# The two heads of a pair alternate in the attention scores

### What does this kernel compute?

```python
# 8 heads of 64 channels, z = q.k / sqrt(64); 1040 tokens
z = jnp.einsum('bqhd,bkhd->bhqk', qi, k).astype(jnp.float32) * scale
log_beta = jax.nn.log_sigmoid(z)
log_1m_beta = jnp.where(mask, jax.nn.log_sigmoid(-z), 0.0)
rev = lax.cumsum(log_1m_beta, axis=3, reverse=True)
excl = jnp.concatenate([rev[..., 1:], jnp.zeros_like(rev[..., :1])], axis=-1)
w = jnp.where(mask, jnp.exp(log_beta + excl), 0.0)
return jnp.einsum('bhqk,bkhd->bqhd', w.astype(v.dtype), v)
```

### Which lines change?

The loop over heads goes inside the loop over passes, inside the loop over groups. Bank and count follow the new order: score number 2g + e takes bank (2g + e) mod 3, and the sigmoids come in that order too. The scan of a head still waits for the sigmoid of its own last group; its code is not changed, its count is.

```diff
         def z_count(p, e, g):
-            return 6 * p + 3 * e + g + 1
+            return 6 * p + 2 * g + e + 1
+
+        def z_bank(e, g):
+            return Z_BANKS[(2 * g + e) % 3]
...
-                for e in range(2):
-                    for g, (c0, n) in enumerate(GROUPS):
+                for g, (c0, n) in enumerate(GROUPS):
+                    for e in range(2):
                         act.wait_ge(z_ready, z_count(p, e, g))
-                        act.activation(gates[:, e, c0:c0 + n], ps[:, Z_BANKS[g], 0:n], ACT.Sigmoid,
+                        act.activation(gates[:, e, c0:c0 + n], ps[:, z_bank(e, g), 0:n], ACT.Sigmoid,
                                        scale=-SCALE).then_inc(z_evac, 1)
...
-                for e in range(2):
-                    rows = slice(DH * e, DH * e + DH)
-                    for g, (c0, cols) in enumerate(GROUPS):
-                        before = z_count(p, e, g) - 3
-                        if before > 0:
-                            pe.wait_ge(z_evac, before)
-                        elif g == 2:
-                            pe.wait_ge(unit_evac, FIRST + 1)
-                        for s, m in PASSES:
-                            last = pe.matmul(ps[:, Z_BANKS[g], 0:cols], q[s][rows, p, :], keys[m][rows, c0:c0 + cols],
+                rows = [slice(DH * e, DH * e + DH) for e in range(2)]
+                for g, (c0, cols) in enumerate(GROUPS):
+                    before = z_count(p, 1, g) - 3
+                    if before > 0:
+                        pe.wait_ge(z_evac, before)
+                    if p == 0 and g == 1:
+                        pe.wait_ge(unit_evac, FIRST + 1)
+                    for s, m in PASSES:
+                        for e in range(2):
+                            last = pe.matmul(ps[:, z_bank(e, g), 0:cols], q[s][rows[e], p, :], keys[m][rows[e], c0:c0 + cols],
                                              start=(s == m == 0), stop=(s == 1))
-                        last.then_inc(z_ready, 1)
+                            if s == 1:
+                                last.then_inc(z_ready, 1)
```

### Where does the old version spend its time?

How to read it: one execution, slowest core, us unless ns; L and a number is a source line. 1 busy time by engine, 2 the same in 40 slices (tenths; PEclk the granted TensorE clock), 3 DMA queues, 4 the chain that set the end, 5 groups by cost and what they waited for, 6 DMA issues and landing times.

```text
span 325.0 us, 4309 instructions; the slowest of 8 cores (322.1 to 325.1 us)
## 1 busy us (share of the span) xinstructions
PE 285.7 (88%) x1569; PEld 250.9 (77%) x1569; DVE 235.8 (73%) x284; ACT 154.1 (47%) x237; POOL 148.8 (46%) x105
## 2 busy tenths in 40 slices
PE   7799997799679968999999999987888898888982
PEld 2799987799669967999999988765766677666761
DVE  1105889986886898559354876479889988899853
ACT  1022585554112301450145579665755577555732
POOL 2010159754990495213220467976443664436631
PEclk9598899999797997999999999999999999999998
DMA  6999999695020100201020059999999999997001
GB/s 135 287 340 317 308 302 248 213 272 208 0 68 0 67 0 0 67 1 42 24 65 2 0 172 284 323 324 352 332 323 305 337 318 342 321 334 266 2 0 65
DMA packets 17668, 59.85 MB, mean 184 GB/s; under 512 B 1888, under 2 KB 3040, under 8 KB 17648
## 3 DMA queue, kind: packets, MB, share of 16 engines
q1 hardware_dynamic: 17648, 59.58, 57.9%
HBM read 59.05 MB, written 0.52 MB: 183 GB/s over the span
## 4 chain that ended last, share of the span: by engine, by line
DVE 34%; PE 30%; ACT 11%; issue 11%; DMA 6%; POOL 6%; SPq 1%; POOLq 0%; ACTq 0%; DVEq 0%
PE ps L984 10%; DVE late L725 9%; DVE early L725 6%; DVE conv L719 6%; PE ps L937 6%; DVE gates L795 4%; ACT late L528 4%; DMA xn_ring<-window 4%; PE ps L1040 3%; ACT early L528 3%; DMA raw<-weights 2%; POOL late L472 2%; PE ps L1025 2%; PE ps L1057 2%; DVE gates L799 2%
## 5 line engine op out<-in xcount | busy, mean ns | idle before, releaser
L984 PE MATMUL ps<-ht_hi,early 128*128 128x346 f32 (+1 forms) x288 | 76.0, 338 | 0.0
L984 PEld LDWEIGHTS ps<-ht_hi,early 128*128 128x128 f32 x288 | 53.0, 197 | 0.9 <-issue 0.6
L984 PE MATMUL ps<-ht_lo,early 128*128 128x346 f32 (+1 forms) x144 | 47.7, 331 | 0.0
L719 DVE SCALAR_TENSOR_TENSOR conv<-u,par,conv 128x128 f32<-128x128 f32 x68 | 36.5, 598 | 0.0
L937 PE MATMUL ps<-x_own_t,raw 128*128 128x158 f32 (+1 forms) x192 | 29.8, 323 | 3.1 <-DMA raw<-weights 3.1
L937 PEld LDWEIGHTS ps<-x_own_t,raw 128*128 128x128 f32 x192 | 28.9, 218 | 4.5 <-DMA raw<-weights 4.5
L467 POOL TENSOR_TENSOR gates<-gates 128x1039 f32<-128x1039 f32 x4 | 15.4, 3849 | 36.8 <-DVE gates L795 36.8
L725 DVE TENSOR_TENSOR early<-raw,early 128x1024 fp32r<-128x1024 f32 x18 | 27.1, 1515 | 6.0 <-ACT early L528 6.0
L1115 PE MATMUL ps<-late,h_hi 128*128 128x512 f32 x96 | 31.0, 405 | 0.2 <-DVE h_lo L857 0.2
L725 DVE TENSOR_TENSOR late<-raw,late 128x1024 fp32r<-128x1024 f32 x14 | 27.5, 1972 | 4.4 <-ACT late L528 4.3
L984 PEld LDWEIGHTS ps<-ht_lo,early 128*128 128x128 f32 x144 | 28.5, 198 | 0.0
(11 more groups left out here) (147 smaller groups left out, 656.9 us busy)
## 6 DMA issues: line engine op xcount, KB each, us to landing
raw<-weights SPq DMA_DIRECT2D x55, 512.0 KB, 12.7
raw_v<-weights SPq DMA_DIRECT2D x13, 512.0 KB, 16.3
raw_w<-weights SPq DMA_DIRECT2D x9, 512.0 KB, 17.4
xt_raw<-window_t SPq DMA_DIRECT2D x8, 520.0 KB, 11.0
raw_floor<-weights SPq DMA_DIRECT2D x8, 512.0 KB, 17.4
xn_ring<-window SPq DMA_DIRECT2D x7, 512.0 KB, 8.0
raw_q<-weights SPq DMA_DIRECT2D x4, 512.0 KB, 17.4
raw_u<-weights SPq DMA_DIRECT2D x4, 512.0 KB, 18.0
```

Of the source, the lines that this page charges most:

```text
L719: dve.scalar_tensor_tensor(out=conv[:, c, :], in0=u[:, c, i:i + P], scalar=conv_w[:, c, HALO - i:HALO - i + 1], in1=conv[:, c, :], op0=ALU ...
L984: last = pe.matmul(ps[:, unit_bank(i), 0:cols], w[s][:, k, :], ht[m][:, k, c0:c0 + cols], start=(k == 0 and s == m == 0), stop=(k == KD - ...
```

### How fast was the old version?

| | us |
|---|---|
| time, median of 3 runs | 326.96 (326.93 to 328.07) |
| span of the profiled execution, page's core | 325.0 (eight cores: 322.1 to 325.1) |
| PE busy | 285.7 (88%) |
| DVE busy | 235.8 (73%) |
| ACT busy | 154.1 (47%) |
| POOL busy | 148.8 (46%) |

### What was predicted before the run?

The scores were taken as bound by a relay of PE products, ACT sigmoids and DVE scans. 3 x 1.9 = 5.7 us plus about 0.5 for pair 3 gave 6.2 us, waits perhaps absorbing a little: 332.8 us, range 330.0 to 335.3.

### What happened to the run time?

New time over old: 1.017, so slower.

The changed kernel took 332.69 us (331.33 to 333.6, 4 runs) beside 326.94 us for the kernel before on the same chip: a ratio of 1.017, interval 1.0136 to 1.0204, or 5.75 us slower. In some executions of any of these kernels the cores of one die show a lower granted clock and take longer; all ratios and intervals here leave those out, while the times are medians of all executions. The profiled execution's span on its slowest core, core 3, was 330.5 us.

A forecast was written before the change was run, and what follows sets the result against it.

The forecast's parts named there:

- the start of the scan sets the time of pairs 0 to 2: At the scores, the chain of waits runs through the scans, so when the first scan can start counts: 5.7 us.
- the order of sigmoids and the three banks both delay it: Head 0's third sigmoid becomes fifth of six, and later column groups wait for sigmoids to free banks: scan 1.9 us later.
- The size of the delay: In pairs 0 to 2 the scan starts about 4.1 us after the first product, 1.9 later; without overlap 2.4 later.
- three rounds of products and a sigmoid: Before head 0's scan: 0.85 + 0.46, then twice 0.87 + 0.46, with 0.05 per handover, about 4.1 us.
- The first round: First column group of a pair's scores: about 0.85 us from its start to its first sigmoid, then 0.46.
- The second and third: Later column groups of a pair's scores, each waiting for a freed bank: 0.87 us, then 0.46 each.
- Two neighbouring products, one of each head: Products in different row halves were expected to overlap on PE, a pair costing about 0.22 us, estimated.
- Pair 3: the step that missed: At pair 3's scores the chain stays on PE; waiting for the third sigmoid, its last product issues about 0.5 us later.
- The scan term: Late first scans in pairs 0 to 2: 3 x 1.9 = 5.7 us.
- The way to the other side: After the scores, DVE's later idle time swallows late scans and overlapped products return PE 0.5 us per pair: about 326 us.

The follow-up runs named there:

- the heads in threes: The changed kernel with a score's three products issued together and each score waiting only for its own bank; repeat 330.39 us, ratio 1.0061 to the kernel before.

### Why was the prediction right?

The outcome, 5.75 us slower (332.69 us, ratio 1.017), has one main cause: the scan of head 0 starts 3.90 us after the first product of its pair instead of 2.22, because its last sigmoid comes fifth instead of third and because three banks make PE and ScalarE take turns.

**That the start of the scan sets the time of pairs 0 to 2: shown.** With nothing changed in the old kernel but that the scan waits for all six sigmoids, the scan started 1.35 us later and the intervals between the scores of pairs 1, 2 and 3 grew by 1.3 us each; the kernel was slower by a ratio of 1.010 with PE's products untouched. With the change the delay is 1.68 us and the same intervals grew by 1.6 each. From pair 0 to pair 1 it was 1.6 as well, comparing cores at like clocks (medians 30.23 to 31.86 us, and 31.83 to 33.46). One open end: with the scan held back alone the stages add up to 4.5 us and the kernel's time to 3.3 us (2.3 to 4.3).

**That the order of sigmoids and the three banks both delay it: shown, and divided.** With the heads alternating only score by score, so that each score waits for its own bank, the delay was 0.75 us a pair and the ratio 1.0061, beside 1.0152 for the change measured with it (intervals 1.0034 to 1.0089 and 1.0106 to 1.0197). With products alternating and a fourth bank it was 0.75 as well, ratio 1.0067. The other 0.93 us a pair therefore belong to the need of two free banks out of three.

**The size of the delay: 1.9 us forecast, 1.68 measured.** The forecast counted three rounds of products and a sigmoid up to the scan. The first round was right (0.84 us from the first product to the first sigmoid, 0.85 forecast). The second and third took 0.78 us from PE's restart to the sigmoid, not 0.87. Two neighbouring products, one of each head, were put at 0.22 us by an estimate; they start together, and the next two follow 0.26 us later after a round's first two and 0.16 us later after its second.

**Pair 3: the step that missed.** The forecast kept the path behind pair 3's scores on PE and added 0.5 us for a later last product. Measured, the stretch from these scores to the output projection grew by 0.9 us (13.8 to 14.7), and the chain of waits left PE for the scan and DVE: PE's own block is only 0.34 us longer (3.04 to 3.38), and most of the rest is a new wait of PE for DVE's `mix_lo`, of 0.7 us. Before, `mix_lo` was ready just in time, but DVE itself had stood idle for 0.80 us ahead of it, waiting for ACT (core 4):

```profile
185.86 0.69 DVE L843 TENSOR_TENSOR mix_lo<-conv,conv_f32r 128x512 fp32r<-128x512 f32 x1 [0.80 <-ACT conv_f32r L624]
```

That idle time took up about the first 0.75 us of the scan's delay. A delay of 0.75 us, in the two kernels above, cost pair 3 nothing; of 1.35 us, with PE's products untouched, 0.6 came through; of 1.68 us, 0.9. So beyond 0.75 us the scan sets the time here too. With the fourth bank PE's block was 0.6 us shorter than before in pair 3, and PE only waited 0.6 us for the same `mix_lo`.

**Sum.** Forecast: 3 x 1.9 + 0.5 = 6.2 us, less a little. Measured by stages: 1.62 + 1.64 + 1.66 + 0.92 = 5.8 us. The scan term was too large by 0.8 us and pair 3's too small by 0.4. These errors cancel in part, so some of the closeness of the total is luck.

**The way to the other side failed at both ends.** The prediction's strongest argument against a loss (about 326 us) was that DVE's later idle time swallows the late scans and that overlapped products give PE 0.5 us a pair back. DVE swallowed next to nothing of the delay in pairs 0 to 2, since PE was already waiting for DVE behind those scans (2.8 us behind pair 1's before, 4.1 after; only 0.2 behind pair 2's, 1.5 after); in pair 3 it swallowed 0.75 us. And the time that overlapped products save is given back in waits between the groups (4.6 us in all). Even where a fourth bank let PE keep a gain, a block of 2.45 us instead of 3.04, the time was no better than with the heads in threes, because PE's products are not what the scan waits for last.

The Trainium skill, page "TensorEngine Tiling (Array Packing)", section "PSUM Bottleneck", says that tiling speeds up TensorE but not the evacuation of PSUM. The trace agrees: six products, two by two, now go out in about 0.8 us, while one sigmoid takes 0.46 us (median) as before.

### What carries over to other kernels?

Before making two streams alternate, look at what the consumer waits for: if it needs one stream whole, alternating puts the last piece of that stream near the end of both. Count the buffers too: work issued in pairs needs two free at once, and three buffers then turn a pipeline into a relay. A faster producer is worth nothing where its consumer sets the pace, and an engine that already waits downstream pays for nearly the whole delay; idle time on the way, as ahead of `mix_lo` here, takes up its own length and no more.

### What did the runs show of the hardware?

Products on different halves of the partitions overlapped whether or not the program alternated them. With head 0's three products issued ahead of head 1's three, both heads' first products still started together (x2 at 143.14 us in that trace). In the old order head 1's first product had to wait for a free bank: it starts at 106.34 us, 0.05 us after the end of the first sigmoid (105.83 + 0.46). Whether it would otherwise have run beside nine products ahead of it, no run shows. The Trainium skill, page "TensorE: Matmul & The Clock Gate", section "The mechanism" in its part on packing, has matmuls start and end in strict program order. The starts in the trace of before differ: the first product of head 1 starts at 106.34 us and the last one of head 0, issued ahead of it, at 106.38, and here the measurement decides.

A sigmoid lasts 0.46 us, yet two of them fit in 0.81 us when both inputs are ready: the second starts 0.36 us after the first. In the old order the six took 2.69 us, 0.45 from start to start. We put the difference down to inputs that come score by score; no run separates that from other causes.

The stretch from pair 0 to pair 1 differs by 1.6 us between cores of one execution (30.2 and 31.8 us), and the clock differs with it. Two cores of the kernel before, the same stretch (window, us, busy time and instructions of PE, PEld, DVE, ACT and POOL, granted clock, DMA share, GB/s), core 3 first and core 4 in the second fence:

```profile
96.00:104.00 8.00, 7.54 (x54) 7.31 (x55) 6.49 (x17) 2.41 (x5) 0.80 (x1) 1.00 0.00 0
```

```profile
96.00:104.00 8.00, 7.50 (x45) 7.50 (x46) 5.38 (x15) 2.24 (x4) 0.85 (x1) 0.79 0.00 0
```

PE is equally busy, but at a granted clock of 1.00 it gets through 54 products and at 0.79, part of the stretch at the lower level of 1.2 GHz, through 45. How busy PE was before doesn't tell the two kinds of core apart: on cores 0 and 1 of the same execution it was busy for 4.63 and 4.64 us from 90 to 97 us, and from 97 to 104 us core 0 was granted 1.00 and core 1 0.76. Both kinds of core occur in the kernel before and in the changed one, so it blurs the times and doesn't explain the difference between the kernels.
